# A hybrid decoder trunk on eight cores: units of the projection and of the output moved between the x tiles, another slot plan for the last group, and half of the late low parts on GpSimd

## What was changed

`MAIN` is reordered: cb 0 goes ahead of x 0, cb 1 between x 0 and x 1, output unit 0 behind x 1, and output unit 1 between x 2 and x 3. Output units 2 to 7 then follow z 3 in order of number. For the last x tile every piece is tapped and gated within its own slot, ahead of the side jobs. The side jobs of an x pair stand at other slots, closer together for the last group, and `turn_x` of the first half waits for the piece that holds its tokens and not for the whole tile. GpSimd makes the low part of the second half of output units 3 to 7 instead of VectorE, with a semaphore of its own.

```diff
--- before.py
+++ after.py
@@ -62,6 +62,7 @@
 
 
 PIECES = ((0, 348), (348, 694), (694, L))
+PIECE_AT_HALF = [next(n for n, (_, end) in enumerate(PIECES) if META + HALF * (half + 1) <= end) for half in range(2)]
 SPLITS_FIRST = ("C", "gc")
 SPLITS = 2
 RAWS = 4
@@ -88,10 +89,9 @@
 
 
 MAIN = [("V", 0), ("V", 1), ("q", 0), ("q", 1), ("K", 0), ("cc", 0), ("cc", 1), ("K", 1), ("ch", 0), ("ch", 1), ("K", 2),
-        ("g", 0), ("g", 1), ("K", 3), ("C", 0), ("C", 1), ("gc", 0), ("gc", 1), ("B", 0), ("x", 0), ("x", 1),
-        ("B", 1), ("z", 0), ("x", 2), ("x", 3), ("B", 2), ("z", 1), ("x", 4), ("x", 5), ("B", 3), ("z", 2), ("x", 6), ("x", 7),
-        ("z", 3), ("cb", 0), ("cb", 1), ("out", 0), ("out", 1), ("out", 4), ("out", 5), ("out", 2), ("out", 3),
-        ("out", 6), ("out", 7)]
+        ("g", 0), ("g", 1), ("K", 3), ("C", 0), ("C", 1), ("gc", 0), ("gc", 1), ("B", 0), ("cb", 0),
+        ("x", 0), ("cb", 1), ("x", 1), ("out", 0), ("B", 1), ("z", 0), ("x", 2), ("out", 1), ("x", 3), ("B", 2), ("z", 1), ("x", 4), ("x", 5),
+        ("B", 3), ("z", 2), ("x", 6), ("x", 7), ("z", 3), ("out", 2), ("out", 3), ("out", 4), ("out", 5), ("out", 6), ("out", 7)]
 _columns = {"V": C_V, "q": C_Q, "cc": C_CC, "ch": C_CH, "C": C_C, "g": C_G, "gc": C_GC, "cb": C_CB, "z": C_Z, "out": 0}
 UNITS = [(kind, n, _columns[kind] + 2 * P * n) for kind, n in MAIN if kind in _columns]
 UNIT_PARTS = {"V": CH, "cc": 2, "ch": 2, "C": 2}
@@ -115,6 +115,16 @@
 
 
 assert [t for (k, t), _ in chunk_list() if k == "tile"] == list(range(len(TILES)))
+
+
+def low_on_pool(kind, n, half):
+
+    return kind == "out" and n >= 3 and half == 1
+
+
+POOL_LOWS = [c for c, ((which, n), half) in enumerate(chunk_list()) if which == "unit" and low_on_pool(*UNITS[n][:2], half)]
+DVE_LOWS = [c for c, ((which, n), half) in enumerate(chunk_list()) if which == "unit" and c not in POOL_LOWS]
+CHUNK_OF = {holder: c for c, holder in enumerate(chunk_list())}
 
 
 class Plan:
@@ -155,7 +165,7 @@
 
         gates = [self.to_gate] if self.to_gate else []
         self.to_gate = conv
-        last = conv == (len(TILES) - 1, len(PIECES) - 1)
+        at_once = conv is not None and conv[0] == len(TILES) - 1
         jobs = self.due.pop(self.slot, [])
         if splits_first:
             self.splits()
@@ -163,13 +173,13 @@
             self.add("tap_0", conv)
         for piece in gates:
             self.add("tanh", piece)
-        for job in jobs if not last else []:
+        for job in jobs if not at_once else []:
             self.add(*job)
         if conv:
             self.add("taps", conv)
         for piece in gates:
             self.add("gate", piece)
-        if last:
+        if at_once:
             self.add("tanh", conv)
             self.add("gate", conv)
             self.to_gate = None
@@ -257,9 +267,9 @@
             elif n % 2 == 1:
                 g = n // 2
 
-                at = (2, 3, 5, 6, 7, 8, 9) if g == HEADS - 1 else (3, 4, 6, 7, 8, 9, 10)
-                jobs = [(at[0], ("turn_x", (g, 0))), (at[1], ("states", (g, 0))), (at[1], ("turn_x", (g, 1))), (at[2], ("states", (g, 1))),
-                        (at[3], ("scan", g)), (at[4], ("norm", g)), (at[5], ("norm_end", g)), (at[6], ("turn_y", g))]
+                at = (1, 2, 2, 3, 4, 4, 5, 5) if g == HEADS - 1 else (3, 4, 4, 6, 7, 8, 9, 10)
+                jobs = [(at[0], ("turn_x", (g, 0))), (at[1], ("states", (g, 0))), (at[2], ("turn_x", (g, 1))), (at[3], ("states", (g, 1))),
+                        (at[4], ("scan", g)), (at[5], ("norm", g)), (at[6], ("norm_end", g)), (at[7], ("turn_y", g))]
             s.tile(kind, n, jobs)
         else:
             if (kind, n) == ("ch", 1):
@@ -468,7 +478,7 @@
         params_in = sem("params_in")
         raw_in = [sem(f"raw_in{n}") for n in range(RAWS)]
         tile_hi, tile_lo = sem("tile_hi"), sem("tile_lo")
-        unit_hi, unit_lo = sem("unit_hi"), sem("unit_lo")
+        unit_hi, unit_lo, unit_lo_pool = sem("unit_hi"), sem("unit_lo"), sem("unit_lo_pool")
         out_done, out_half = sem("out_done"), sem("out_half")
         x_sq, x_ms, x_rs, x_n, x_tr = (sem(f"x_{n}") for n in ("sq", "ms", "rs", "n", "tr"))
         u_hi_ok = sem("u_hi_ok")
@@ -533,7 +543,9 @@
             (which, n), half = CHUNKS[c]
             if which == "tile":
                 return tile_lo, n + 1
-            return unit_lo, 2 * n + half + 1
+            if c in POOL_LOWS:
+                return unit_lo_pool, POOL_LOWS.index(c) + 1
+            return unit_lo, DVE_LOWS.index(c) + 1
 
         def raw_count(c):
 
@@ -630,7 +642,12 @@
                 eng.tensor_tensor(to, to, lmat[:, :, :], ALU.add).then_inc(done, 1)
 
             for step, a in STEPS:
-                if step == "split" and CHUNKS[a][0][0] == "tile":
+                if step == "split" and a in POOL_LOWS:
+                    (which, n), half = CHUNKS[a]
+                    raw, hi, lo = chunk_views(a)
+                    eng.wait_ge(unit_hi, 2 * n + half + 1)
+                    eng.tensor_tensor(lo, raw, hi.bitcast(F32), ALU.subtract).then_inc(unit_lo_pool, 1)
+                elif step == "split" and CHUNKS[a][0][0] == "tile":
                     raw, hi, lo = chunk_views(a)
                     eng.wait_ge(tile_hi, CHUNKS[a][0][1] + 1)
                     eng.tensor_tensor(lo, raw, hi.bitcast(F32), ALU.subtract).then_inc(tile_lo, 1)
@@ -859,7 +876,7 @@
         def _(eng):
             own = dve_own
             for step, a in STEPS:
-                if step == "split" and CHUNKS[a][0][0] == "unit":
+                if step == "split" and a in DVE_LOWS:
                     (which, n), half = CHUNKS[a]
                     raw, hi, lo = chunk_views(a)
                     eng.wait_ge(unit_hi, 2 * n + half + 1)
@@ -1211,7 +1228,8 @@
                         hi, lo = (weights(u, x)[:, 0:KD * UW].rearrange("p (k n) -> p k n", k=KD)[:, :, part * P:(part + 1) * P] for x in (0, 1))
                         cols = slice(OWN0 - HALO, L)
                         if part == 0:
-                            eng.wait_ge(unit_lo, 2 * u + 2)
+                            for half in range(2):
+                                eng.wait_ge(*low_count(CHUNK_OF[("unit", u), half]))
 
                         for k in range(KD):
                             if k > 0:
@@ -1234,7 +1252,7 @@
                         eng.wait_ge(part_ok, b // 2 + 1)
                         for k in range(KD):
                             if k % HK == 0:
-                                eng.wait_ge(unit_lo, 2 * u + k // HK + 1)
+                                eng.wait_ge(*low_count(CHUNK_OF[("unit", u), k // HK]))
                             eng.matmul(dst[0:r, 0:w], u_hi[:, k, ca:cb], hi[:, k, :], start=k == 0, stop=False)
                             eng.matmul(dst[0:r, 0:w], u_hi[:, k, ca:cb], lo[:, k, :], start=False, stop=False)
                             ins = eng.matmul(dst[0:r, 0:w], u_lo[:, k, ca:cb], hi[:, k, :], start=False, stop=k == KD - 1)
@@ -1299,7 +1317,8 @@
                     turn(t_ps[1][0:META, 3 * P:4 * P], b_t[:, 0:META]).then_inc(filled["t1"], 1)
                 elif step == "turn_x":
                     g, half = a
-                    eng.wait_ge(gate_ok, len(PIECES) * (CONV_TILES.index(TILE_OF["x", 2 * g + 1]) + 1) + 1)
+                    done = PIECE_AT_HALF[half] + 1
+                    eng.wait_ge(gate_ok, len(PIECES) * CONV_TILES.index(TILE_OF["x", 2 * g + 1]) + done + 1)
                     for i in range(4):
                         b = 4 * half + i + 1
                         ca, cb = token_cols(b)
@@ -1362,7 +1381,7 @@
                     for half, n in ((0, 0), (0, 1), (1, 0), (1, 1)) if a != OUTS[-1] else ((0, 0), (1, 0), (0, 1), (1, 1)):
                         y = [(k if a < 4 else q)[:, (2 * a + half) % 8, :] for k, q in ((y_hi, ys_hi), (y_lo, ys_lo))]
                         hi, lo = (weights(u, x)[:, half * D:(half + 1) * D] for x in (0, 1))
-                        eng.wait_ge(unit_lo, 2 * u + half + 1)
+                        eng.wait_ge(*low_count(CHUNK_OF[("unit", u), half]))
                         cols = slice(n * HALF, (n + 1) * HALF)
                         first, last = (a, half) == (OUTS[0], 0), (a, half) == (OUTS[-1], 1)
                         eng.matmul(o_ps[n], y[0], hi[:, cols], start=first, stop=False)
```

## What the kernel has to compute

```python
u = rmsnorm(h, norm_w[layer])
proj = jnp.einsum('bld,de->ble', u, w_in[layer])
(q, k, v, g_attn, c_b, c_c, c_h, g_conv, z, xbc, dt) = jnp.split(proj, IN_SPLIT_POINTS, axis=-1)
y_attn = diff_attention_branch(q, k, v, ...) * jax.nn.silu(g_attn)
y_conv = short_conv_branch(c_b, c_c, c_h, sconv_w[layer]) * jax.nn.silu(g_conv)
y_ssm = ssd_branch(z, xbc, dt, ...)          # conv, silu, chunked scan, D skip, gate by z, group rmsnorm
y = jnp.concatenate([y_attn, y_conv, y_ssm], axis=-1)
h = h + jnp.einsum('ble,ed->bld', y, w_out[layer])
...
return rmsnorm(h, final_norm_w)[:, N_META:]
```

## Where the time went without the edit

| | |
|---|---|
| median of 3 runs | 432.69 us (432.06 to 434.1) |
| span of the profiled execution, slowest core | 429.4 us (cores 424.4 to 429.4) |
| TensorE busy | 401.6 us (94%) |
| VectorE busy | 286.5 us (67%) |
| ScalarE busy | 201.4 us (47%) |
| GpSimd busy | 71.0 us (17%) |
| chain that ended last | TensorE 71%, VectorE 14%, issue 5%, DMA 5%, ScalarE 3% |

### Profiler output for the unedited kernel

The page is one execution under the profiler, slowest core; times in us unless marked ns, Lnnn a source line. Parts: engine busy times, 40 slices in busy tenths (PEclk is TensorE's granted clock), DMA queues, the critical chain, the costliest instruction groups (busy, mean ns, idle before and its releaser), DMA issues.

```text
span 429.4 us, 6808 instructions; the slowest of 8 cores (424.4 to 429.4 us)
## 1 busy us (share of the span) xinstructions
PE 401.6 (94%) x2696; PEld 375.8 (88%) x2696; DVE 286.5 (67%) x457; ACT 201.4 (47%) x359; POOL 71.0 (17%) x61
## 2 busy tenths in 40 slices
PE   0899999999999999998999999999999999999964
PEld 0699999997989888887999999999999999998742
DVE  0688160587856636564888883789469895688854
ACT  3566331573616334452456533654245564464552
POOL 3111020020201800009522220322021220000010
PEclk9999999999999999999999999999999999999998
DMA  7983050452613416046013210121104125008771
GB/s 158 317 278 99 3 148 2 133 169 89 161 39 98 108 41 196 2 107 189 0 50 104 93 50 1 53 95 50 49 2 148 49 99 148 2 11 258 242 268 54
DMA packets 12596, 44.70 MB, mean 104 GB/s; under 512 B 1666, under 2 KB 1667, under 8 KB 12564
## 3 DMA queue, kind: packets, MB, share of 16 engines
q1 hardware_dynamic: 12564, 44.26, 33.7%
HBM read 43.73 MB, written 0.52 MB: 103 GB/s over the span
## 4 chain that ended last, share of the span: by engine, by line
PE 71%; DVE 14%; issue 5%; DMA 5%; ACT 3%; POOL 0%; SPq 0%; POOLq 0%; ACTq 0%; DVEq 0%
PE ps L1205 12%; PE ps L1207 12%; PE ps L1206 12%; PE ps L1238 6%; PE ps L1240 6%; PE ps L1239 5%; DVE n_lo L866 5%; PE ps L1161 5%; PE ps L1327 3%; PE ps L1219 2%; DMA gates<-in_norm_w 2%; ACT n_hi L681 2%; PE ps L1279 2%; PE ps L1256 2%; DMA raw_w<-in_w_out 1%
## 5 line engine op out<-in xcount | busy, mean ns | idle before, releaser
L1205 PE MATMUL ps<-u_hl,t_hi 128*128 128x346 f32 (+1 forms) x384 | 125.7, 327 | 1.0 <-DVE k_flat L963 1.0
L1207 PE MATMUL ps<-u_hl,t_lo 128*128 128x346 f32 (+1 forms) x384 | 123.4, 321 | 0.0
L1206 PE MATMUL ps<-u_hl,t_hi 128*128 128x346 f32 (+1 forms) x384 | 123.2, 321 | 0.0
L866 DVE TENSOR_TENSOR n_lo<-raw_w,n_hi 128x1024 fp32r<-128x1024 f32 (+1 forms) x56 | 71.7, 1304 | 19.1 <-ACT n_hi L681 19.1
L1044 DVE SCALAR_TENSOR_TENSOR region<-region,par 128x346 f32<-128x346 f32 (+1 forms) x108 | 77.0, 713 | 9.1 <-ACT region L810 6.4
L636 POOL TENSOR_TENSOR t_lo<-raw_w,t_hi 128x1024 fp32r<-128x1024 f32 x16 | 39.9, 2499 | 216.2 <-ACT t_hi L681 216.2
L1205 PEld LDWEIGHTS ps<-u_hl,t_hi 128*128 128x128 f32 x384 | 72.2, 188 | 1.7 <-DVE k_flat L963 1.3
L1206 PEld LDWEIGHTS ps<-u_hl,t_hi 128*128 128x128 f32 x384 | 72.2, 188 | 0.1
L1207 PEld LDWEIGHTS ps<-u_hl,t_lo 128*128 128x128 f32 x384 | 72.3, 188 | 0.0
L1238 PE MATMUL ps<-n_hi,u_hl 128*128 128x256 f32 (+3 forms) x240 | 69.9, 291 | 1.5 <-DVE n_lo L866 1.3
L1240 PE MATMUL ps<-n_hi,u_hl 128*128 128x256 f32 (+3 forms) x240 | 68.6, 286 | 0.0
(11 more groups left out here) (208 smaller groups left out, 530.9 us busy)
## 6 DMA issues: line engine op xcount, KB each, us to landing
raw_w<-w_chunks SPq DMA_DIRECT2D x54, 512.0 KB, 3.8
raw_w<-in_w_out SPq DMA_DIRECT2D x16, 512.0 KB, 5.2
region<-seq SPq DMA_DIRECT2D x8, 512.0 KB, 11.1
raw_w<-w_wide SPq DMA_DIRECT2D x2, 544.0 KB, 13.7
gates<-in_norm_w SPq DMA_DIRECT2D x1, 512.0 KB, 8.4
gates<-seq SPq DMA_DIRECT2D x1, 512.0 KB, 8.2
convs<-in_final_norm_w SPq DMA_DIRECT2D x1, 512.0 KB, 9.0
out<-convs SPq DMA_DIRECT2D x2, 256.0 KB, 2.2
```

The costliest lines, as they stand in the source:

```text
L866: eng.tensor_tensor(lo, raw, hi.bitcast(F32), ALU.subtract).then_inc(unit_lo, 1)
L1205: eng.matmul(dst[:, 0:cb - ca], hi, u_hi[:, k, ca:cb], start=k == 0, stop=False)
L1206: eng.matmul(dst[:, 0:cb - ca], hi, u_lo[:, k, ca:cb], start=False, stop=False)
L1207: ins = eng.matmul(dst[:, 0:cb - ca], lo, u_hi[:, k, ca:cb], start=False, stop=k == KD - 1)
```

## Timing with the edit

The kernel now needs 2.4% more time.

The changed kernel took 442.81 us (median of 4 runs, 441.43 to 444.28) against 432.38 us before: a ratio of 1.0237, 95% interval 1.0197 to 1.0276. It is slower by 10.4 us; 430.0 us were forecast, with 433.2 as the upper end.

The account below looks back on a forecast made before the run. TensorE was taken as the limit around the first x tiles, waits for weights' low parts behind the last. 4.9 us saved, less 2.0 for a new wait and 0.5 for VectorE, gave 2.4 gained: 430.0 us, range 426.8 to 433.2.

Parts of the forecast that it names:

- I allow 0.5 us: Around the first x tiles: cost of four moved units' low parts on an already full VectorE, 0.5 us.
- VectorE, at 9.09 of 10, is close behind: Around the first x tiles, 270 to 280 us: TensorE limits at 9.58 of 10 us busy, VectorE nearly as full.
- Both waits (3.4 us): Behind the last x tile: output units' waits for low parts of weights, 1.46 and 1.94 us, expected to go.
- the slow pace (1.5 us): Behind those waits: matmuls at 0.63 instead of 0.40 us, about 1.5 us extra in one unit, expected to go.
- a new wait of about 2 us: Last group's scan-to-norm chain, estimated at 5 us, covered by only one output unit of some 2.8 us.
- four VectorE steps: Part of the scan-to-norm chain, read from 317.78 to about 319.5 us at 0.43 us each.
- GpSimd's slower low parts should stay hidden: Low parts given to GpSimd: slower there, but expected to stay hidden; no cost in the sum.
- The named way to the other side, 436 us: First x tiles: full VectorE queue delays tap chains and low parts about 1 us per moved unit; new wait doubles; slower 0.14.

Follow-up runs that it names:

- four mendings: Changed kernel with cb 0 one tile later, group 0's turn one slot later, all units' low parts on VectorE, only the last x piece gated at once: 437.15 us.

## Afterwards

### Why the prediction was wrong

The prediction was 430.0 us, a gain of 2.4; the changed kernel took 442.81 against 432.38. The main cause: the stretches into which the units were moved were priced by TensorE's time and by VectorE's busy share, with 0.5 us for more VectorE work, and they lost 10 us by the order in which jobs meet on engines and banks. From the last part of C 1 to z 0, with two cb units and output unit 0 put in, 5.4 us were lost beyond the units' own work: TensorE came to wait for a VectorE that GpSimd's passes hold up. From z 0 to z 1, with output unit 1 put in, 4.6 were lost, 3.5 of them because two jobs on one PSUM bank fell into one slot. Gating every piece of the last x tile at once cost 1.9, and the end gained 1.4.

- **"I allow 0.5 us" for the four units' low parts on VectorE, as the only price of the earlier stretch: the step that failed.** The two stretches of the moved units lost 10 us, and mostly not by these low parts: with them left out, the kernel still took 441.88 us. What the sum put at nothing is who waits for whom once the units stand there. From the last part of C 1 to z 0 the kernel took 79.44 us where the old work and the moved units come to 74.05. With seven of the eight GpSimd passes on C left out, and all of VectorE's program kept, the stretch fell to 75.9 us; with the moved units' low parts left out alone, to 78.1; with both, to 74.54. The effects add up: 3.6 us for GpSimd's taps of C, 1.3 for the low parts, which are made two units ahead of their use and so fell, for the cb units, into the place where GpSimd convolves C.
- **"VectorE, at 9.09 of 10, is close behind" TensorE: part of that was standing time.** VectorE's passes that read two operands from SBUF take longer while GpSimd works: a gate pass took 0.52 us alone and 2.71 us behind a GpSimd pass of 2.36 us. The Trainium skill, "SBUF — State Buffer", section "Who interferes with whom", says that a VectorE instruction with two SBUF inputs contends with a GpSimd instruction that reads SBUF, and that the port pair they share is an exclusive lock; the trace agrees, with 2.71 us against 0.52. The blocked time stands in the trace as a longer instruction, not as idle time. In the 270 to 280 us of the kernel before, one step behind a scan took 2.54 us beside a GpSimd pass of 2.41, where the three ahead of it took 0.42:

```profile
271.58 0.42 DVE L1120 TENSOR_TENSOR y_an<-y_an,xdt_xd 128x256 f32<-128x256 f32 x1
272.04 2.54 DVE L1122 TENSOR_TENSOR y_an<-y_an,z_tok 128x256 f32<-128x256 f32 x1
```

- **Part of the lateness was there before; who waits for it was new.** Before, three taps behind B 0 took 4.36 us and a gate pass 2.73, but the tiles that stand there are emptied from PSUM by ScalarE, and TensorE waited for nothing between 198 and 249 us. A cb unit is emptied by VectorE, so TensorE waited 2.29 us for its bank on the slowest core, and the low parts made the gated attention late as well (a wait of 0.66 us there, 2.2 on other cores). With the two cb units put back at the end, 4.4 of the 5.4 us were gone from this stretch. With cb 0 one tile later both waits went, and the turn of B 0 waited 2.7 us instead; the stretch stayed at 79.7 us.
- **The slot plan was not priced at all: 3.5 of the 4.6 us between z 0 and z 1.** Output unit 0 is one more slot between x 1 and B 1, and with it the turn of group 0 and the segment sums of group 1, which use one PSUM bank, stood in the same slot: waits of 0.62 and 2.64 us, and matmuls at 0.49 instead of 0.32 us behind them. With the turn one slot later this stretch fell from 51.8 to 48.3 us and the kernel from a ratio of 1.0237 to 1.0148 against the one before. A wait of the segment sums for VectorE (1.57 us) is left, and its cause stays open.
- **Gating every piece of the last x tile at once, not priced either: 1.9 us.** It puts group 3's segment preparation behind the gate in VectorE's queue, and the segment sums waited 1.61 us. In a kernel with four mendings, among them only the last piece gated at once, the stretch from z 2 to z 3 was back at 34.13 us; with each of the other three alone it stayed at 36.0.
- **"Both waits (3.4 us) and the slow pace (1.5 us) go", less "a new wait of about 2 us": right in kind, too large in sum.** The weight waits fell to 1.4 us, the slow pace went (a matmul of 0.40 us to the end, at a granted clock of 1.00), and the new wait was 2.08 us. The end gained 1.4 us on the median core, and 2.3 from slowest core to slowest core (52.05 to 38.16 us, with 11.63 moved away), where 4.9 - 2.0 = 2.9 were forecast: the 4.9 us were read on the slowest core alone, and the waits in them, 3.4 us there, were 1.6 to 3.7 on the others. The new wait came out right although one of its rows was read short: of the "four VectorE steps" at 0.43 us each, the fourth took 2.54 us in the group that was read (at 319.16, beside a GpSimd pass). In the last group of the changed kernel it took 0.42, so this error cost nothing.
- **"GpSimd's slower low parts should stay hidden": wrong by about 1 us.** What was left of the weight waits was for GpSimd; with all low parts on VectorE the end was about 1.1 us shorter, which the time of the whole kernel did not resolve.
- **The named way to the other side, 436 us, had the direction and half of the place.** Around the first x tiles a late VectorE did cost more than a microsecond for each unit moved there (5.4 us for three), but by what TensorE waited for, the gated attention and the cb result, and not by tap chains and low parts; the bank clash was not in it, and the doubled wait at the end did not come.

With the slot clash, the gating and GpSimd's low parts undone, cb 0 one tile later, and the four units still ahead of the last x tile, the kernel took 437.15 us: about half of the loss is gone (5.4 of 10.5 us by the stretches). Against the kernel before beside these runs the ratio is 1.0044, but that one took 434.55 us there and 432.38 beside the changed kernel. The first stretch kept its 5.4 us; an order that keeps the cb units' low parts clear of the taps of C was not tried.

### What to carry to other kernels

A unit that is moved brings its loads and its low parts along, as far ahead as they are prefetched: look at what VectorE and GpSimd do at that place, and at which engine empties its bank, not only at whether TensorE and the DMA engines have room. Where jobs are placed by counting slots, every unit put in between shifts them against each other; write the steps of each slot out before and after, and look for two that use one PSUM bank. Cut both traces at points that the change leaves alone: a stretch that comes out the same to 0.1 us on all cores shows that the two executions can be compared there.

### What was not expected of the hardware

- A VectorE pass with two SBUF operands that began just behind a GpSimd pass lasted about what was left of that pass and its own time: 2.71 instead of 0.52 us, behind one of 2.36. It went the other way too: the first of GpSimd's multiplies on C took 2.03 us beside a low part of VectorE (at 198.46 us), the next one 1.04.
- Short waits cost about as much again through TensorE's clock. In the stretch from z 0 to z 1 on the slowest core 2.8 us more of waits came with a loss of 5.5 us. Behind waits of 0.62 and 2.64 us the granted clock was 0.50, the lower of its two levels (1.2 GHz), from 294 to 300 us, while TensorE was busy again from 295 on; a matmul took 0.49 us there and 0.32 at the full clock. The Trainium skill, "TensorE: Matmul & The Clock Gate", section "What's actually happening", says that the clock is set by how busy TensorE has been recently, at 1.2 GHz when idle and 2.4 GHz when busy; the trace agrees, with 0.49 us against 0.32.
